# Attention scores of a head pair in PSUM banks of their own, their first piece inside the preceding projection, and the mask of invalid keys added on VectorE

**Trace summary.** The page is one execution under the profiler, slowest core; times in us unless marked ns, Lnnn a source line. Parts: engine busy times, 40 slices in busy tenths (PEclk is TensorE's granted clock), DMA queues, the critical chain, the costliest instruction groups (busy, mean ns, idle before and its releaser), DMA issues.

```text
span 1994.9 us, 32869 instructions; the slowest of 8 cores (1989.6 to 1994.9 us)
## 1 busy us (share of the span) xinstructions
PE 1813.0 (91%) x12185; PEld 974.4 (49%) x12356; DVE 849.1 (43%) x1431; ACT 606.2 (30%) x1264; POOL 170.8 (9%) x330
## 2 busy tenths in 40 slices
PE   0148999999999999998998999999999999999997
PEld 0135666465656555664444444444444444444443
DVE  2036664687888836665698100000000100023068
ACT  2036461566666646663247100000000000000000
POOL 2100000101010011001010110110000001000000
PEclk9999999999999999998998999999999999999999
DMA  9999443475846286658795596664543455775566
GB/s 196 170 209 229 99 90 84 70 133 85 154 65 109 44 131 103 107 86 192 231 178 139 82 148 108 104 108 85 106 72 67 73 85 105 157 160 115 118 195 206
DMA packets 67420, 249.40 MB, mean 125 GB/s; under 512 B 8032, under 2 KB 8512, under 8 KB 61888
## 3 DMA queue, kind: packets, MB, share of 16 engines
q0 software_dynamic: 46080, 167.79, 51.5%
q1 hardware_dynamic: 21184, 79.50, 12.3%
HBM read 391.91 MB, written 23.12 MB: 208 GB/s over the span
## 4 chain that ended last, share of the span: by engine, by line
PE 77%; DMA 9%; DVE 6%; issue 4%; ACT 3%; POOL 0%; DVEq 0%; SPq 0%; ACTq 0%; POOLq 0%
PE pp_S L1234 15%; PE pp_ps L1234 15%; PE pp_ps L778 10%; PE pp_ps L774 9%; DMA sb_slot<-w_ada 5%; PE pp_S L1249 4%; PE pp_H L1249 4%; PE pp_ps L1249 3%; PE pp_S L774 2%; PE pp_H L956 2%; PE pp_S L778 2%; PE pp_S L940 2%; PE pp_ps L1145 2%; DMA sb_xb<-xs 1%; PE pp_S L1145 1%
## 5 line engine op out<-in xcount | busy, mean ns | idle before, releaser
L1234 PE MATMUL pp_S<-sb_h2T,sb_half 128*128 128x512 bf16 x1378 | 310.6, 380 | 8.2 <-ACT sb_h2T L1293 6.6
L1234 PE MATMUL pp_ps<-sb_h2T,sb_half 128*128 128x512 bf16 x1376 | 309.0, 379 | 1.7
L774 PE MATMUL pp_ps<-sb_hT,sb_half 128*128 128x512 bf16 x1061 | 248.9, 385 | 9.7 <-DVE sb_hT L1753 5.2
L1234 PEld LDWEIGHTS pp_S<-sb_h2T,sb_half 128*128 128x128 bf16 x1408 | 137.3, 98 | 171.5 <-issue 8.9
L1234 PEld LDWEIGHTS pp_ps<-sb_h2T,sb_half 128*128 128x128 bf16 x1408 | 136.9, 98 | 163.9
L774 PEld LDWEIGHTS pp_ps<-sb_hT,sb_half 128*128 128x128 bf16 x1104 | 105.4, 99 | 123.5 <-issue 14.6
L778 PE MATMUL pp_ps<-sb_half,sb_hT 128*128 128x256 bf16 x1344 | 161.1, 274 | 0.0
L2139 DVE TENSOR_TENSOR sb_actT<-sb_sgb,pp_S 128x512 bf16<-128x512 f32 x44 | 30.2, 687 | 261.4 <-PE pp_S L1234 248.2
L2139 DVE TENSOR_TENSOR sb_actT<-sb_sgb,pp_ps 128x512 bf16<-128x512 f32 x44 | 30.2, 687 | 261.4 <-PE pp_ps L1234 255.2
L778 PEld LDWEIGHTS pp_ps<-sb_half,sb_hT 128*128 128x128 bf16 x1344 | 129.1, 98 | 14.9
L1249 PE MATMUL pp_S<-sb_ringE,sb_actT 128*128 128x512 bf16 x520 | 129.0, 379 | 0.6
(11 more groups left out here) (209 smaller groups left out, 2256.2 us busy)
## 6 DMA issues: line engine op xcount, KB each, us to landing
sb_half<-w_f POOLq DMA_DIRECT2D x88, 512.0 KB, 12.1
sb_slot<-w_ada POOLq DMA_DIRECT2D x64, 512.0 KB, 16.5
sb_half<-w_in POOLq DMA_DIRECT2D x64, 512.0 KB, 15.2
sb_ringE<-w_f POOLq DMA_DIRECT2D x44, 512.0 KB, 7.8
sb_xb<-xs SPq DMA_DIRECT2D x16, 1024.0 KB, 18.4
sb_slot<-w_o POOLq DMA_DIRECT2D x20, 512.0 KB, 12.7
sb_adaR<-w_adam POOLq DMA_DIRECT2D x16, 512.0 KB, 9.5
sb_x1p<-xs SPq DMA_DIRECT2D x8, 1024.0 KB, 16.9
```

The source lines that it names most:

```text
L774: mm = pe.matmul(bank, w[:, kc, c0:c0 + 128], hT[tg][:, kc, :], start=kc == 0, stop=kc == 15)
L1234: mm = pe.matmul(ps[b_ + part], slot8[2 * i + part][:, kc, c0:c0 + 128], h2T[:, kc, th_ * 512:(th_ + 1) * 512], start=kc == 0, stop=kc == 15)
```

**Timings so far.**

| what | value |
|---|---|
| median of 3 runs | 1999.67 us (1995.66 to 2000.0) |
| the profiled execution | 1996.43 us, span of its slowest core 1994.9 us |
| spans of the 8 cores | 1989.6 to 1994.9 us, mean granted clock 0.986 to 0.991 |
| TensorE matmul busy (PE) | 1813.0 us, 91% of the span |
| VectorE (DVE) / ScalarE (ACT) / GpSimd (POOL) busy | 849.1 / 606.2 / 170.8 us |
| attention part | about 357 to 702 us of the span |
| score matmuls (L940) | 256, starting from 357.0 to 701.5 us |
| mask matmuls (L942) | 72, starting from 357.0 to 658.2 us |
| bias subtraction (L1924) | 64, 1492 ns each |

**Computes.**

```python
def one_chunk(args):
    n, qc = args
    kb = lax.dynamic_slice_in_dim(k_pad, n * CHUNK, BAND, axis=1)   # BAND = 576 keys
    vb = lax.dynamic_slice_in_dim(v_pad, n * CHUNK, BAND, axis=1)
    s = jnp.einsum('bthd,bjhd->bhtj', qc, kb).astype(jnp.float32) * scale + bias
    valid = band_pos >= (N_PAST_CHUNKS - n) * CHUNK
    s = jnp.where(valid, s, -jnp.inf)
    p = jax.nn.softmax(s, axis=-1).astype(vb.dtype)
    return jnp.einsum('bhtj,bjhd->bthd', p, vb)
```

**Modification.**

- The second head's scores start at column 896 of `S3` instead of 640, so head 0 fills bank 2 and the first 128 columns of bank 3, head 1 the last 128 columns of bank 3 and all of bank 4. The adaLN columns move to the free middle of bank 3.
- The first matmul of a block (head 0, its last 128 keys) and the waits ahead of it are issued inside the projection piece before the block, 2 matmuls (4 for V) before its end. The remaining three follow after the piece, in the order head 1 (512 columns), head 0 (512), head 1 (128).
- The 72 mask matmuls go, with their operands `mrow`, `big_r` and `one_r`, four memsets on GpSimd and four small VectorE instructions. For T < 12 VectorE's subtraction is split in two: one `scalar_tensor_tensor` that adds the mask value `mcol` over the invalid columns, one `tensor_tensor` over the rest.

```diff
@@ -106,7 +106,7 @@
         last[b] = name
 
     for nb in (*range(8, 16), *range(20, 24)):
-        bank["A", nb] = 4 if nb < 16 else 5
+        bank["A", nb] = 3 if nb < 16 else 5
         before["A", nb] = ("A", nb - 1) if nb not in (8, 20) else None
     return bank, before
 
@@ -233,9 +233,7 @@
     gng_t = const("gng_t", [128, 128], F32)
     atsb = [const("atsb%d" % i, [128, 256], BF16) for i in range(2)]
     onb2 = [const("onb2_%d" % i, [128, 256], BF16) for i in range(2)]
-    mrow = const("mrow", [128, 512], BF16)
-    big_r = const("big_r", [128, 128], F32)
-    one_r = const("one_r", [128, 128], BF16)
+    mcol = const("mcol", [128, 1], F32)
     h2row = [sb("h2row%d" % i, MIX + i * 4 * KB, [128, 2048], BF16) for i in range(2)]
     jrow = sb("jrow", MIX + 8 * KB, [128, 2048], BF16)
     rb1 = sb("rb1", MIX, [128, 2048], F32)
@@ -313,6 +311,8 @@
     H3 = nc.alloc_psum_tensor("pp_H", [128, 1536], F32)
     ps = [lowb[0][:], lowb[1][:]] + [S3[:, i * 512:(i + 1) * 512] for i in range(3)] + [H3[:, i * 512:(i + 1) * 512] for i in range(3)]
     psb = [p.bitcast(BF16) for p in ps]
+
+    scored = bass.AP(S3, 0, [[1536, 128], [896, 2], [1, 640]])
 
     psP = H3[:].bitcast(BF16)[:, 0:2048].rearrange("p (b c) -> p b c", b=2)[:, :, 0:640]
 
@@ -425,11 +425,6 @@
     def pool_prog(g):
         p_const.inc(g.memset(epst[:], EPS), "eps")
         p_const.inc(g.memset(onec[:], 1.0), "one")
-        p_const.inc(g.memset(big_r[:], NEG), "big")
-        p_const.inc(g.memset(one_r[:], 0.0), "row0")
-        g.wait_ge(p_const.h, p_const.at("row0"))
-        p_const.inc(g.memset(one_r[0:1, :], 1.0), "rowa")
-        p_const.inc(g.memset(one_r[64:65, :], 1.0), "row")
 
         def load(sem, dst, src, block, *event):
             flat = dst[:].rearrange("p k n -> p (k n)")
@@ -723,11 +718,12 @@
                     pe.wait_ge(sem.h, count)
             if kind == "A":
                 nb, = arg
+                c0 = 128 if nb < 16 else 256
                 place, sem = ada_place(nb)
                 once(sem, "A", nb)
                 for j in range(lo // 4, hi // 4):
                     for kc in range(16):
-                        mm = pe.matmul(bank[:, 256 + j:257 + j], place[:, kc, j * 128:(j + 1) * 128], c_act[:, kc:kc + 1], start=kc == 0, stop=kc == 15)
+                        mm = pe.matmul(bank[:, c0 + j:c0 + j + 1], place[:, kc, j * 128:(j + 1) * 128], c_act[:, kc:kc + 1], start=kc == 0, stop=kc == 15)
                 if hi == 16:
                     pe_unit.inc(mm, *name)
                 return
@@ -906,9 +902,12 @@
         def before_a(ga, T):
             return (ga, T - 1) if T > 8 else ((ga - 1, 15) if ga > 0 else None)
 
-        def scores(ga, T, pair):
-            par = ga % 2
-            pr = pair
+        def score(ga, T, pair, hd, lo, hi):
+            rows, off = slice(hd * 64, (hd + 1) * 64), (T - 8) * 128
+            return pe.matmul(S3[:, hd * 896 + lo:hd * 896 + hi], qT[ga % 2][rows, pair, off:off + 128], kT[ga % 2][rows, pair, off + lo:off + hi], start=True, stop=True)
+
+        def scores_open(ga, T, pair):
+
             if T == 8 and pair == 0:
                 for u in (("K", ga, 3, 0), ("K", ga, 3, 1), ("Q", ga, 1, 0), ("Q", ga, 1, 1)):
                     sem, count = evac(u)
@@ -922,27 +921,18 @@
                 pe.wait_ge(sem.h, count)
                 pe.wait_ge(v_state.h, v_state.at("h", 3, 1))
 
+            pe_s.inc(score(ga, T, pair, 0, 512, 640), "shared", ga, T, pair)
+
+        def scores(ga, T, pair):
+            was = (ga, T) if pair == 1 else before_a(ga, T)
             if pair == 1 and (ga, T - 8) in ADA_ATTN:
                 unit("A", ADA_ATTN[ga, T - 8], lo=0, hi=8)
             elif pair == 0 and was is not None and (was[0], was[1] - 8) in ADA_ATTN:
                 unit("A", ADA_ATTN[was[0], was[1] - 8], lo=8, hi=16)
-            off = (T - 8) * 128
-            invalid = (12 - T) * 128
-
-
-            for hd, lo, hi in ((0, 512, 640), (1, 384, 640), (0, 0, 512), (1, 0, 384)):
-                rows = slice(hd * 64, (hd + 1) * 64)
-                q = qT[par][rows, pr, off:off + 128]
-                if hd == 1 and lo == 0:
-                    pe.wait_ge(pe_s.h, pe_s.at("shared", ga, T, pair))
-                o_ = S3[:, hd * 640 + lo:hd * 640 + hi]
-                m = min(max(invalid - lo, 0), hi - lo)
-                mm = pe.matmul(o_, q, kT[par][rows, pr, off + lo:off + hi], start=True, stop=m == 0)
-                if m > 0:
-                    mm = pe.matmul(o_[:, 0:m], one_r[rows, :], mrow[rows, off + lo:off + lo + m], start=False, stop=True)
-                if lo == 512:
-                    pe_s.inc(mm, "shared", ga, T, pair)
-            pe_s.inc(mm, ga, T, pair)
+            score(ga, T, pair, 1, 128, 640)
+            score(ga, T, pair, 0, 0, 512)
+            pe.wait_ge(pe_s.h, pe_s.at("shared", ga, T, pair))
+            pe_s.inc(score(ga, T, pair, 1, 0, 128), ga, T, pair)
 
         def p_tr(ga, T, pair):
             was = (ga, T) if pair == 1 else before_a(ga, T)
@@ -983,8 +973,6 @@
                 mm = pe.transpose(psb[7][:, 512 + a2 * 128:512 + (a2 + 1) * 128], onb[T % 2][:, a2 * 128:(a2 + 1) * 128], ident_b[:])
             pe_tr.inc(mm, "onb", ga, T)
 
-        once(v_const, "mrow")
-        once(p_const, "row")
         for ga in range(4):
             for s in range(8):
                 T = 8 + s
@@ -994,19 +982,28 @@
                 def piece(i):
                     unit(*pieces[i][:-2], lo=pieces[i][-2], hi=pieces[i][-1])
 
+                def piece_scores(i, *after):
+                    name, lo, hi = pieces[i][:-2], pieces[i][-2], pieces[i][-1]
+                    cut = hi - (4 if name[0] == "V" else 2)
+                    unit(*name, lo=lo, hi=cut)
+                    scores_open(*after)
+                    unit(*name, lo=cut, hi=hi)
+                    scores(*after)
+
                 if was is None:
+                    scores_open(ga, T, 0)
                     scores(ga, T, 0)
                 piece(0)
                 if was is not None:
                     p_v(*was, 1)
-                piece(1)
-                scores(ga, T, 1)
+                piece_scores(1, ga, T, 1)
                 p_tr(ga, T, 0)
                 piece(2)
                 p_v(ga, T, 0)
-                piece(3)
                 if s < 7 or ga < 3:
-                    scores(*((ga, T + 1) if s < 7 else (ga + 1, 8)), 0)
+                    piece_scores(3, *((ga, T + 1) if s < 7 else (ga + 1, 8)), 0)
+                else:
+                    piece(3)
                 p_tr(ga, T, 1)
                 if was is not None:
                     o_tr(*was)
@@ -1310,7 +1307,7 @@
             return ps[UNIT_BANK[name]]
 
         a.wait_ge(consts.h, consts.at("first"))
-        a.wait_ge(p_const.h, p_const.at("row"))
+        a.wait_ge(p_const.h, p_const.at("one"))
         tables_silu()
         a_const.inc(act(c_act[:], c_f[:], AF.Silu), "c_act")
         a.wait_ge(v_const.h, v_const.at("lbl"))
@@ -1761,10 +1758,8 @@
         v_const.inc(v.tensor_scalar(out=homl[:], in0=lbt[:], scalar1=-0.25, scalar2=0.25, op0=ALU.mult, op1=ALU.add), "homl")
         v_const.inc(v.tensor_scalar(out=lbh[:], in0=lbt[:], scalar1=0.25, scalar2=0.75, op0=ALU.mult, op1=ALU.add), "lbh")
         v_const.inc(v.tensor_scalar(out=nq[:], in0=lbt[:], scalar1=0.25, scalar2=-0.25, op0=ALU.mult, op1=ALU.add), "nq")
-        v.wait_ge(p_const.h, p_const.at("row"))
-        for i in range(4):
-            ins = v.tensor_scalar(out=mrow[:, i * 128:(i + 1) * 128], in0=big_r[:], scalar1=valid[:, 4 + i:5 + i], scalar2=-NEG, op0=ALU.mult, op1=ALU.add)
-        v_const.inc(ins, "mrow")
+        v_const.inc(v.tensor_scalar(out=mcol[:], in0=valid[:, 4:5], scalar1=NEG, scalar2=-NEG, op0=ALU.mult, op1=ALU.add), "mcol")
+        v.wait_ge(p_const.h, p_const.at("one"))
         def x_norm(T):
             v.wait_ge(v_rs.h, v_rs.at("x", T))
             v_norm.inc(v.tensor_scalar(out=xrow[T][:], in0=xrow[T][:], scalar1=rst[T][:, 0:1], scalar2=nmt[T][:, 0:1], op0=ALU.mult, op1=ALU.add), "x", T)
@@ -1779,6 +1774,7 @@
         v.wait_ge(v_mod.h, v_mod.at("m1"))
         v_mod.inc(v.tensor_scalar(out=modfm[:, 16:32], in0=modfm[:, 16:32], scalar1=1.0, scalar2=None, op0=ALU.add), "sc1")
         v.wait_ge(v_mod.h, v_mod.at("sc1"))
+        v.wait_ge(v_const.h, v_const.at("mcol"))
 
 
         def ln_a(T):
@@ -1847,7 +1843,8 @@
                 cols = slice(64 + 2 * ga, 66 + 2 * ga)
                 ins = v.tensor_tensor(out=modfm[:, cols], in0=bank[:, 0:2], in1=bada[:, cols], op=ALU.add)
             else:
-                ins = v.tensor_tensor(out=modfm[:, 4 * ga:4 * ga + 4], in0=bank[:, 256:260], in1=bada[:, 4 * ga:4 * ga + 4], op=ALU.add)
+                c0 = 128 if ga < 16 else 256
+                ins = v.tensor_tensor(out=modfm[:, 4 * ga:4 * ga + 4], in0=bank[:, c0:c0 + 4], in1=bada[:, 4 * ga:4 * ga + 4], op=ALU.add)
             v_ev.inc(ins, *name)
 
         for T in range(4):
```

(6 more changed lines are left out.)

**Outcome.** Change in run time: -0.17%.

The changed kernel takes 1996.32 us, the kernel before 2000.53 us (medians of 20 runs each); the ratio is 0.9983 with a 95% interval of 0.9976 to 0.9990. By the ratio that is 3.4 us less (2.0 to 4.8 us): a small gain, clear of the noise. The profiled execution took 1995.01 us, with core spans of 1985.0 to 1993.5 us. Single executions of either kernel took up to 2316 us, with one die at a lower granted clock; the medians count them, the ratios do not.

What follows compares the result with a forecast made beforehand. The prediction took TensorE to bound attention, through its time for each of 64 score blocks. Savings of 4.1 (mask matmuls), 1 (banks and early piece) and 0.9 us (start) sum to 6 us, giving 1994 us, range 1989 to 2000.

Steps and rivals of the forecast that it cites:

- Faster: Whole kernel: the case that the change makes it take less time than before, chance 0.57.
- same: Whole kernel: the case that its time stays as before, chance 0.34.
- TensorE is the bound in the attention part: Attention, 64 score blocks: TensorE busy 340.77 of 345 us, so its time per block counts; it hardly ever waits for VectorE.
- the mask matmuls are worth 4.1 us: Masked score blocks in attention: removing these matmuls from TensorE saves 1.03 us per group, 4.1 us for four groups.
- the new banks and the first piece inside the projection together save 0 to 2 us: Score blocks: no shared-bank wait but a second pair of tile changes, 0.71 against 0.73 us, at most 0.03 each.
- the start gains 0.9 us from four memsets less: Program start: GpSimd's first weight load, at 2.15 us behind memsets, leaves about 0.9 us sooner, and the start waits for it.
- the strongest way to the slower side: First score piece in the projection: tile changes cost double, 0.4 us; 13 us more, 8 us net, so 2007 us.

**Why the prediction was right in direction and range, and where it missed.**

The main cause of the gain is the mask matmuls leaving TensorE. Moved to VectorE, with neither the new banks nor the early piece, the mask took 3.65 us off the attention part (344.1 to 340.45 us) and gave a ratio of 0.9976; put back on TensorE alone in the changed kernel, it added 3.75 us (341.3 to 345.05 us) and the ratio was 1.0004. The new banks and the early piece together cost 0.85 to 0.95 us. The four kernels form a table of attention parts (first to last bias subtraction, median of 8 cores, one execution each) in us:

| | old banks, block in one | new banks, first piece early |
|---|---|---|
| mask on TensorE | 344.1 | 345.05 |
| mask on VectorE | 340.45 | 341.3 |

Point by point, of a prediction of 1994 us, 6 us less than before, in a range of 1989 to 2000 us; measured were 1996.32 us and 3.4 us less (2.0 to 4.8), a little over half of what was forecast. "Faster", the likeliest case at 0.57, came, but by only 0.17%, so it lies close to "same", which had 0.34.

- That TensorE is the bound in the attention part, so that its time per block counts and VectorE's 32 more instructions do not: held. TensorE is busy for 339.97 of 342.6 us after the change, and VectorE's subtraction grew from 1492 to 1700 ns in the first tile of a group without a wait of TensorE for it.
- That the mask matmuls are worth 4.1 us (0.17 us per block in the first two tiles of a group, 0.115 and 0.06 in the next two): held, a little too high, measured 3.65 and 3.75 us.
- That the new banks and the first piece inside the projection together save 0 to 2 us, counted as 1 (0.73 us per block before, 0.71 after, each with its tile changes): this step failed in its sign. Together they cost about 0.9 us. The three pieces at the block's place took 0.49 us (from 405.18, when the last of two projection matmuls begun at 404.75 and 0.216 us apart had streamed, to the transposes at 405.67) and not 0.46; the first piece inside the projection took 0.25 us as computed, so the sum was 0.74 us. In the last piece I had counted 0.05 us of columns and 0.09 us for the change back to full tiles, and it took 0.17 us from its start to the transposes.
- The two parts of that step were then taken apart. With the first piece back at the head of the block, the new banks with their order of pieces kept, the attention part was 338.85 us: so the new banks by themselves save 1.6 us (from 340.45), and putting the first piece inside the projection costs 2.45 us (to 341.3), 0.04 us per block. The early place alone takes back more than the banks' gain. Without it the ratio to the kernel before was 0.9967 (0.9955 to 0.9979), against 0.9983 for the whole change.
- That the start gains 0.9 us from four memsets less: mis-sized, and its effect not shown. The first weight load left at 1.62 instead of 2.15 us, 0.53 us sooner; 0.43 us of idle, for which the profile names no cause, now lie ahead of it. But the first bias subtraction started at 358.2 us after the change and at 356.05 before (medians of 8 cores, one execution each), and in the three other runs with that earlier load at 356.1, 355.6 and 355.2, in the one with the memsets back at 356.5. That scatter is larger than the term.
- That the strongest way to the slower side was a double price of the early piece: it did not come. One more such piece per block cost 16.3 us over 63 pieces, 0.26 us each, where 0.25 had been worked out. The sum for this case was also uneven: from 0.25 to the 0.4 us that it names are 0.15 us, 10 us over 64 blocks, and not 13.

What an early piece pays is the change between half-height tiles (64 rows, the scores) and full tiles (128 rows, the projections). Around the first piece in the changed kernel 0.25 us pass between the streaming of the projection matmuls on its two sides, and its own 128 columns are 0.05 of that. Where full-height adaLN matmuls follow the projection there is no such gap: they start at 448.73, with the projection streamed by 448.72. Nor do semaphore waits explain it: in the kernel with two early pieces in each projection the second had none ahead of it and still started 0.11 us after the matmuls before it had streamed. The page "TensorEngine Tiling (Array Packing)" of the Trainium skill states under "Key Properties" that changing the tiling mode, not just the tile, drains TensorE. The trace agrees in that the pair of changes costs time, about 0.2 us. It also shows the first piece starting at 404.60, 0.10 us after the matmul ahead of it has streamed and before that matmul's modelled end at 404.66.

What is gained by the early place is the wait for the first piece's semaphore: with the first piece at the head of its block, 0.24 us of idle lay ahead of the last weight load. But most of it falls into the time in which the 512-column pieces stream anyway: the last piece starts 0.37 us after the block's first matmul with the wait, and without it 0.21 us after the first of the three pieces that are left there.

Why the last, short piece behind the wait still held the transposes back for 0.23 us, nearly as long as one of three times its columns did (0.25 us), is open; the exponentials that the transposes read had been done 0.41 us before. It is why moving the first piece back gave 2.45 us and not the 7 to 8 expected. A layout in which the two heads share no bank was not tried.

**What to carry to other kernels.**

When an engine is full, work that a neighbour with idle time can fold into an instruction it runs anyway is a likely gain, and its size can be read as the difference of two blocks in the timeline, with and without it. A small half-height matmul put between full-height ones is not filler: price it with both tile changes (0.26 us here, against 0.05 us of columns) before using it to hide a wait. And where a change has several parts, look at a stretch that repeats (here 64 blocks, the same within 0.5 us on 8 cores): it separated parts of 1 us which the total of 2000 us could not.

**What the runs showed that was not expected.**

- After a semaphore wait of TensorE for its own earlier matmul, the last piece of 128 columns not only started late (0.37 us after the block's first matmul). The transposes behind it also came later after its start: 0.23 us, against 0.17 us for the same piece without the wait.
- Splitting VectorE's subtraction from PSUM in two cost 0.21 us for 1280 columns (1286 + 414 against 1492 ns), and TensorE's waits for VectorE stayed at 1.2 us.
